# All units of two mixers as three fp32r products, Vector's long operations in pieces, first memory unnormed

### What does this kernel compute?

```python
for l in range(2):
    h = rms_norm(x, norm_mix_g[l])
    a_x, a_y, m_u, m_o, m_i, m_f, xa_q, gate_pre = split_columns(h @ w_in[l])
    xa_c = causal_dwconv(a_x, conv_rg_w[l], conv_rg_b[l])
    y_rg = rg_lru(xa_c, ...) * gelu(a_y)          # gates, decay, scan
    y_ml = mlstm_branch(m_u, m_o, m_i, m_f, ...)  # conv, silu, q, k, v, decayed scores
    mem_n = rms_norm(mem, mem_norm_g[l])
    y_xa = memory_attention(xa_q, mem_n, w_kv[l])
    gates = sigmoid(gate_pre + b_merge[l])        # 3 branches x 1024
    x = x + (gates[0] * (y_rg @ w_br_rg[l]) + gates[1] * (y_ml @ w_br_ml[l])
             + gates[2] * (y_xa @ w_br_xa[l])) @ w_out[l]
    x = x + (swiglu if l == 0 else moe_swiglu)(rms_norm(x, ...))
```

### What does the change do?

The queries, the heads' gates and the merge gates become `from_parts` units. Their high parts get buffers of their own, and their remainders are written over the weights in the ring, so that the slot stays held until the unit's matmuls are done. The activations' high part moves over the loaded memory (`memT`), and the second merge gate over the normalised activations (`hT`), which nothing reads any more. On VectorE and ScalarE the convolutions, the gate rows, the reciprocal and the scan are interleaved with the splits, the reciprocal in four pieces. TensorE computes the values (mlv) right after the first gate (rga), and the scores and values of the heads stand one unit further apart. In the first layer the memory is split without its norm, `mem` times its gain; the factor of each token is applied to the keys and values afterwards, and the sum of squares follows the second memory unit. The memory is loaded in four pieces after the vectors, and loaded again during the first feed-forward for the second layer.

```diff
         self.half_of[name] = len(self.halves)
         self.halves += [(self.u[name], name, m) for m in range(2)]
         self.consumed += [("used", len(self.halves) // 2), self.released[-1]]
-        self.released[-1] = ("split", len(self.halves))
+        if not in_place:
+            self.released[-1] = ("split", len(self.halves))
...
     p = Plan()
-    p.out("msum")
     for l in range(2):
         for j in range(8):
+            if (l, j) == (0, 2):
+                p.out("msum")
...
         for j in range(4):
             p.unit("w_in", l * 32 + 16 + j, "qa", l, j)
+            p.split(("qa", l, j), in_place=True)
         for n, (kind, j) in enumerate(MEM_SLOTS):
             p.unit("w_in", l * 32 + {"o": 12, "ay": 4}[kind] + j, kind, l, j)
+            p.split((kind, l, j), in_place=True)
             if 2 <= n < 2 + HEADS:
...
             p.unit("w_in", l * 32 + 20 + j, "gt", l, j)
+            p.split(("gt", l, j), in_place=True)
...
         mem_parts = {"x_hi": tiles(part_at(21504, 23552)), "x_lo": tiles(part_at(6144, 8192))}
-        mix_parts = {"x_hi": tiles(part_at(18480, 20528)), "x_lo": tiles(part_at(32816, 34864))}
+        mix_parts = {"x_hi": tiles(part_at(4096, 6144)), "x_lo": tiles(part_at(32816, 34864))}
+        heads_w = {"w_hi": mix_w["w_lo"]}
...
             _, name, _ = plan.halves[h]
             at = FFN[name[1]] if name[0] in ("w1", "w3", "w2") else {"kv": mix_w, "ax": mix_w, "mu": mix_w}.get(name[0], dil)
+            if name[0] in ("qa", "o", "ay", "gt"):
+                if which == "w_lo":
+                    return ring_parts[:, plan.halves[h][0] % NS, :].rearrange("p (k c) -> p k c", k=KD)[:, :, plan.halves[h][2] * P:
+                                                                                                          (plan.halves[h][2] + 1) * P]
+                at = gt_w if name[0] == "gt" else heads_w
             if name[0] == "br" or name[0] == "wout" and name[1] < 2:
...
                     expert_unit(x, n // MOE_UNITS, n % MOE_UNITS)
 
-            for to, of in FIRST_LOADS:
-                sp.dma_start(to, of).then_inc(first_loaded, 16)
-            bring(0, plan.moe_u)
+            sp.dma_start(vecs[:, :], a["vecs"]).then_inc(vecs_loaded, 16)
+            for q in range(4):
+                sp.dma_start(memT[:, 2 * q:2 * q + 2, :], a["memT"][:, 2 * q:2 * q + 2, :]).then_inc(mem_loaded[q], 16)
+            bring(0, 1)
+            sp.dma_start(mats[:, :], a["mats"]).then_inc(mats_loaded, 16)
+            bring(1, plan.moe_u)
             for i in range(NS):
                 how, count = plan.released[plan.moe_u - NS + i]
                 sp.wait_ge(RELEASES[how], count)
...
 
+            def memory_sums():
+
+                b = bank("msum")
+                pe.wait_ge(mats_loaded, 16)
+                pe.wait_ge(mem_added, 1)
+                pe.matmul(b[:, 0:T], ones, sq_mem[:, 0, :], start=True, stop=True)
+                for m in range(TT):
+                    mm = pe.matmul(b[:, T + m:T + m + 1], sq_mem[:, 0, m * P:(m + 1) * P], ones[:, 0:1], start=True, stop=True)
+                mm.then_inc(bank_full, 1)
+
             def mixer(l):
                 for j in range(8):
...
                 for j in range(4):
-                    columns(take("qa", l, j), lambda k: hT[:, k, :], ("qa", l, j))
+                    from_parts(("qa", l, j), mix_parts)
 
                 for n, (kind, j) in enumerate(MEM_SLOTS):
-                    columns(take(kind, l, j), lambda k: hT[:, k, :], (kind, l, j))
+                    from_parts((kind, l, j), mix_parts)
                     if n < HEADS:
...
                     blocks(w, lambda k: xc[:, k, :], (name, l))
+                    if name == "rga":
+                        w = take("mlv", l).rearrange("p (k c) -> p k c", k=KD)
+                        evacuated(pe, "mu", l, 3)
+                        for g in range(4):
+                            b = bank("mlv", l, g)
+                            for m in range(TT):
+                                for k in range(2):
+                                    mm = pe.matmul(b[:, m * UC:(m + 1) * UC],
+                                                   mu_pad[:, 2 * g + k, PAD + m * P:PAD + (m + 1) * P], w[:, 2 * g + k, :],
+                                                   start=(k == 0), stop=(k == 1))
+                            mm.then_inc(bank_full, 1)
                 for name in ("mlq", "mlk"):
                     w = take(name, l)
...
 
                 for j in range(12):
-                    columns(take("gt", l, j), lambda k: hT[:, k, :], ("gt", l, j))
-                    if ML_FIRST <= j < ML_FIRST + HEADS:
-                        ml_score(l, j - ML_FIRST)
-                    if ML_FIRST + 2 <= j < ML_FIRST + 2 + HEADS:
-                        ml_value(l, j - ML_FIRST - 2)
+                    from_parts(("gt", l, j), mix_parts)
+                    if j in ML_SCORES:
+                        ml_score(l, ML_SCORES.index(j))
+                    if j in ML_VALUES:
+                        ml_value(l, ML_VALUES.index(j))
...
-                            split_high(h)
+                        split_high(h)
                     if i == 2:
                         square(2 * l)
                     if i == KV_NORM:
...
                              lambda b: b[:, :].rearrange("p (k t) -> p k t", k=2), "ax", l, j)
-                act.wait_ge(abs_f, l + 1)
-                act.activation(rows[3], rows[2], ACT.Exp, scale=-1.0).then_inc(exp_f, 1)
+                first, end = mix_halves(l)
                 for j in range(4):
+                    next_half(first, 16 + j, 0, end)
                     copy(qxa[:, 2 * j:2 * j + 2, :], None, "qa", l, j)
+                    next_half(first, 16 + j, 1, end)
+                    if j == 1:
+                        act.wait_ge(abs_f, l + 1)
+                        act.activation(rows[3], rows[2], ACT.Exp, scale=-1.0).then_inc(exp_f, 1)
...
                     if kind == "o":
                         gated(l, kind, j, ACT.Sigmoid, ogate[:, 2 * j:2 * j + 2, :])
                     else:
                         gated(l, kind, j, ACT.Gelu_apprx_tanh, ygelu[:, 2 * j:2 * j + 2, :])
                     if 1 <= n < 1 + HEADS:
                         take_over(("mem", l, n - 1))
+                    next_half(first, 20 + n, 1, end)
                     if n < HEADS:
...
-                for name, to, bias_name in (("rga", ra, "rg_b_a"), ("rgx", ib, "rg_b_x")):
+
+                def block_gates(name, to, bias_name):
                     for g in range(4):
...
+                         "mlv", l, g)
+                act.wait_ge(conv_ml, l + 1)
+                act.activation(cml, cml, ACT.Silu).then_inc(silu_ml, 1)
+                block_gates("rgx", ib, "rg_b_x")
+                act.wait_ge(tanhed, l + 1)
                 for k in range(KD):
                     c = 8 * l + k
                     last = act.activation(ra[:, k, :], ra[:, k, :], ACT.Exp, scale=softp[:, 1, c:c + 1])
                 last.then_inc(decay, 1)
-                for g in range(4):
...
+                for h in range(first, first + NW):
+                    split_high(h, fresh=True)
                 for j in range(12):
                     if j == 0:
                         act.wait_ge(a_ready, l + 1)
-                    if j == 8:
-                        act.wait_ge(rg_done, l + 1)
+                    gt_half(first, j, 0)
                     g, q = j // 4, j % 4
                     two_biased(lambda m: gates[g][:, 2 * q + m, :], ("gt", l, j), ACT.Sigmoid,
...
-                    if ML_FIRST <= j < ML_FIRST + HEADS:
-                        ml_exps(l, j - ML_FIRST)
+                    if j in ML_SCORES:
+                        ml_exps(l, ML_SCORES.index(j))
+                    gt_half(first, j, 1)
+                    if j in ML_VALUES:
+                        ml_den(l, ML_VALUES.index(j))
+                    if j == 1:
+                        act.wait_ge(rg_s, l + 1)
+                        act.activation(pages[17], pages[17], ACT.Sqrt, scale=2.0).then_inc(rg_root, 1)
                     if j == 9:
+                        act.wait_ge(rg_done, l + 1)
                         for k in range(KD):
...
                     prepare(N_FFN0, plan.half_of["wout", 0, 0])
 
-            act.wait_ge(first_loaded, 16 * len(FIRST_LOADS))
+            act.wait_ge(vecs_loaded, 16)
             act.wait_ge(init_done, 1)
+            act.activation(warm[:, :], eps_t[:, :], ACT.Exp)
+            for k in range(KD):
+                act.wait_ge(mem_loaded[k // 2], 16)
+                act.activation(mem_parts["x_hi"][:, k, :], memT[:, k, :], ACT.Copy,
+                               scale=vec("mem_norm_g", 0)[:, k:k + 1]).then_inc(h_hi, 1)
+            for to, of in SMALL_LOADS:
+                act.dma_start(to, of).then_inc(small_loaded, 16)
+            split_high(mix_halves(0)[0])
+            split_high(mix_halves(0)[0] + 1)
```

(207 more changed lines are left out.)

72 lines of the change are left out of this document (30 added, 42 removed), and 2 rows, old and new, of the table PARTS.

### What does the profiler show before the change?

How to read it: one execution, slowest core, us unless ns; L and a number is a source line. 1 busy time by engine, 2 the same in 40 slices (tenths; PEclk the granted TensorE clock), 3 DMA queues, 4 the chain that set the end, 5 groups by cost and what they waited for, 6 DMA issues and landing times. The chain is left out here.

```text
span 2915.8 us, 42341 instructions
## 1 busy us (share of the span) xinstructions
PE 2870.4 (98%) x17664; PEld 2583.3 (89%) x17664; DVE 1980.1 (68%) x2306; ACT 1580.8 (54%) x1928; POOL 64.5 (2%) x76
## 2 busy tenths in 40 slices
PE   7999999999999999999999999999999999999998
PEld 7888899999988898888888888888889999789998
DVE  5534376664452466899999999999977564644664
ACT  5234354444333344778777777777764444544443
POOL 1000010001100010000000000000000000000000
PEclk9999999999999998999999999999999999999999
DMA  6434355555434354899999999999965578124552
GB/s 238 146 122 146 114 191 184 181 184 187 160 116 139 117 173 150 309 343 375 344 360 360 352 368 343 377 343 355 362 258 188 181 180 225 63 78 154 183 179 87
DMA packets 92849, 649.82 MB, mean 223 GB/s; under 512 B 10243, under 2 KB 13571, under 8 KB 14568
## 3 DMA queue, kind: packets, MB, share of 16 engines
q1 hardware_dynamic: 91184, 643.93, 62.5%
q10 hardware_dynamic: 1464, 3.07, 0.3%
HBM read 645.52 MB, written 1.44 MB: 222 GB/s over the span
## 5 line engine op out<-in xcount | busy, mean ns | idle before, releaser
L2374 DVE TENSOR_TENSOR parts<-ring,parts 128x1024 fp32r<-128x1024 f32 x672 | 815.2, 1223 | 80.2 <-ACT parts L1710 31.6
L1710 ACT ACTIVATE parts<-ring 128x1024 fp32r<-128x1024 f32 x672 | 711.2, 1061 | 207.5 <-PE O L1250 139.2
L1987 DVE TENSOR_TENSOR parts<-ring,parts 128x1024 fp32r<-128x1024 f32 x396 | 487.7, 1238 | 419.2 <-ACT parts L1418 418.6
L843 PE MATMUL O<-parts,parts 128*128 128x256 f32 x2592 | 738.1, 285 | 13.7 <-POOL parts L1905 9.3
L844 PE MATMUL O<-parts,parts 128*128 128x256 f32 x2592 | 733.1, 283 | 0.0
L845 PE MATMUL O<-parts,parts 128*128 128x256 f32 x2592 | 732.6, 283 | 0.0
L1418 ACT ACTIVATE parts<-ring 128x1024 fp32r<-128x1024 f32 x396 | 416.4, 1058 | 564.4 <-PE O L845 445.8
L843 PEld LDWEIGHTS O<-parts,parts 128*128 128x128 f32 x2592 | 496.0, 191 | 19.0 <-DVE parts L1987 7.7
L844 PEld LDWEIGHTS O<-parts,parts 128*128 128x128 f32 x2592 | 496.1, 191 | 0.3
L845 PEld LDWEIGHTS O<-parts,parts 128*128 128x128 f32 x2592 | 495.9, 191 | 0.0
L1248 PE MATMUL O<-parts,parts 128*128 128x512 f32 x896 | 352.7, 394 | 1.5 <-issue 1.5
(11 more groups left out here) (312 smaller groups left out, 3084.2 us busy)
## 6 DMA issues: line engine op xcount, KB each, us to landing
ring<-in_moe_w SPq DMA_DIRECT2D x336, 1024.0 KB, 5.0
ring<-in_ffn_w SPq DMA_DIRECT2D x108, 1024.0 KB, 4.9
ring<-in_w_in SPq DMA_DIRECT2D x96, 1024.0 KB, 4.9
ring<-in_w_kv SPq DMA_DIRECT2D x16, 1024.0 KB, 5.3
ring<-in_w_out SPq DMA_DIRECT2D x12, 1024.0 KB, 4.9
ring<-in_w_br_rg SPq DMA_DIRECT2D x8, 1024.0 KB, 4.9
ring<-in_w_br_xa SPq DMA_DIRECT2D x8, 1024.0 KB, 4.8
ring<-in_w_br_ml SPq DMA_DIRECT2D x8, 1024.0 KB, 4.9
```

What stands on the lines that cost most here:

```text
L843: pe.matmul(out, hi, x_hi, start=start, stop=False, skip_group_check=True)
L1710: act.activation(moe_w["w_hi"][h % NWE], ring[:, u % NS, (h % 2) * 1024:(h % 2 + 1) * 1024], ACT.Copy)\
L1987: dve.tensor_tensor(part(h, "w_lo"), half_of_unit(h), part(h, "w_hi"), ALU.subtract).then_inc(w_lo, 1)
L2374: dve.tensor_tensor(moe_w["w_lo"][h % NWE], ring[:, u % NS, (h % 2) * 1024:(h % 2 + 1) * 1024], moe_w["w_hi"][h % NWE], ALU.subtract).then ...
```

### How fast was the old version?

| what | value |
|---|---|
| time, median of 3 | 2918.93 us (2917.63 to 2919.34) |
| the profiled execution's own time | 2917.56 us |
| its span in the trace | 2915.8 us |
| TensorE busy | 2870.4 us, 98% |
| VectorE busy | 1980.1 us, 68% |
| ScalarE busy | 1580.8 us, 54% |
| GpSimd busy | 64.5 us, 2% |
| DMA, mean | 223 GB/s |

### What happened to the run time?

The edit saved 2.3% of the run time.

The changed kernel takes 2851.64 us (median of 4, 2851.14 to 2852.21) against 2919.14 us: ratio 0.9766, 95% interval 0.9750 to 0.9783, so 67.5 us less. The profiled execution has a span of 2849.4 us, 66.4 us less.

What follows compares the result with a forecast made beforehand. The prediction took TensorE to bound the kernel nearly everywhere. From 2919 us it took 67 us for the units and 8 us for the start, and added 12 us of waits: 2856 us, range 2840 to 2882 us.

Steps and rivals of the forecast that it cites:

- The bound: Nearly everywhere in the kernel: TensorE bounds it, busy all 20 us of a first-mixer slice at full granted clock.
- The price of one unit: 48 converted units in both layers' mixers: 6.97 us plain against 5.58 us as three products, 1.39 us each, 67 us less.
- The waits: Both layers' mixers: VectorE, busy 65 to 75 per cent, fits on average; 12 us of waits allowed.
- a way to slower: Converted units: VectorE's fixed order delays each by about 1.8 us; 48 cost 86 us, giving about 2930 us; chance slower 0.03.
- The start: Kernel start: with unnormed memory the first product comes at 11 to 12 us, not 19.3 us; 7 to 9 us less.

### Why was the prediction right, and which terms were off?

**The bound, and the main cause.** The change turns 48 weight units of the two mixers from plain fp32 into three fp32r products. The prediction said that TensorE bounds the kernel, and that a unit in three fp32r products takes it less time than in plain fp32. That is shown. With all 48 converted units put back to plain matmuls, their splits gone with them and everything else kept, the kernel took 2909.2 us; with them converted it takes 2851.6 us. The form of the units is 57.6 of the 67.5 us gained. TensorE was busy 105.6 of 105.6 us in the queries and heads' gates before, and 89.9 of 89.9 us after, so the units themselves became shorter and no wait was removed there. With only half of them put back (one execution) the time was 2880.9 us, 29.3 us more, so the savings of the two halves add up.

The Trainium skill, page "FP8 and Floating Point Precision", section "TensorE Precision Notes", says that true fp32 takes four passes through the array, one for each pair of high and low parts. The traces agree that the ratio lies in this direction: a plain unit of 16 matmuls takes 6.90 us, and 48 products of the same width 5.73 us. If each of the three products were one such pass, three quarters of 6.90 us would be an estimate of 5.18 us by that page; the measured unit is above it.

**The price of one unit: the step that was mis-sized.** The prediction had 6.97 us against 5.58 us, so 1.39 us a unit and 67 us. Measured are 1.27 us a unit, 61.0 us less of busy TensorE in the four stretches from the gate inputs to the block gates and from the merge gates to the head sums (both against the same kernel with these units plain; the stretches themselves are 58.9 us shorter, as 2.1 us of waits are new in them). Both readings were edge errors. A run of 128 records in 27.89 us includes the tail of the last one; from the first start to the start of the next work it was 27.73 us, 6.93 us a unit. And 172 records in 20 us include two that had begun before the stretch, since a product lasts 0.28 us and the next starts 0.118 us later; 48 x 0.118 is 5.65 us. With 6.93 and 5.65 us the term comes to 48 x 1.28 = 61 us. Start to start one converted unit measured 5.73 us, one plain unit 6.90 us.

**The waits: too large, by 10 us.** The prediction allowed 12 us because VectorE would be 65 to 75 per cent busy with only three halves ahead. It was 67 and 70 per cent busy, and TensorE waited nothing in the queries and heads' gates and 1.0 and 1.1 us in the merge gates of the two layers, where the kernel before had idled 0.8 us in each. But the fear was well founded, and it is the pieces and their places that made it empty: with the same work on VectorE, but the convolutions, the reciprocal and the scan each in one bunch beside the converted units, the kernel took 2923.5 us, 71.9 us more, so the whole gain was gone. TensorE then stopped four times in layer 0, 27.8 us in all, and worked at the half clock behind these stops, which added 7.5 us; layer 1 did much the same. The prediction had named a way to slower of nearly this size (2930 us, by 1.8 us of delay at each of the 48 units); the sizes are near each other, but the path is another, a few long stops and the clock behind them. Most of the new order's worth is thus in making the conversion possible; with the units plain it earned only 1.3 and 1.2 us, in the merge gates.

**The start: right in size, by another path.** The first layer's memory is now split unnormed, so that the first product need not wait for its norm. Predicted were a first product at 11 to 12 us and 8 us less. The first product came at 13.86 us, just 5.5 us earlier: the prediction gave the landing of the first weights no time of its own, and they landed only at 11.5 us and were still to be split. The rest came from a steady start: the products no longer stopped and went behind GpSimd's remainders, and the granted clock was up from 17.9 us instead of 32.0 us. The 46th product starts at 32.0 us before and at about 21.1 us after, 11 us earlier. Some was given back: by a clock that fell for about 3.5 us near 70 us, by the sums of squares that now stand among the products (0.8 us), and by some 1 us that I did not trace. At the gate inputs 7.5 us were left. With the old start alone put back the kernel took 2861.8 us, 10.2 us more, and reached the gate inputs 9.4 us later; its trace also has a fall of the clock.

The errors went opposite ways: 6 us too much gain for the units, 10 us too much cost for waits. That the forecast of 2856 us lies within 5 us of the time is in part luck. With 1.3 + 1.2 us from the order and 2.5 us lost elsewhere (1.9 us of them behind 2226.3 us, where one stretch of 31 us has a granted clock of 0.94 against 1.00 before), 2919.1 - 61.0 + 2.1 - 2.5 - 7.5 + 2.5 comes to 2852.7 us.

### What carries over to other kernels?

Where one engine is busy all the time, time a unit of its work from its start to the start of the next work: counts in a stretch take in what overlaps its edges, and 2 records in 172 moved this forecast by 3 us. When work moves onto a second engine, ask for its longest run of other work between two deliveries, not for its share of busy time: at under 70 per cent busy, runs of 9 to 13 us in one piece cost 72 us, the same ones in pieces between the splits left about 1 us of waits a layer. Count deliveries that nothing buffers too: 16.3 of the 55.6 us of stops were for a head's output, not for a split. A new order that earns little alone (2.5 us here) can still be what makes another change pay.

### What did the runs show of the hardware?

A stop of TensorE costs more than itself. In the kernel with VectorE's work in bunches, after a wait of 9.08 us, the next products came 0.21 us apart instead of 0.12 us for some 3 us, at a granted clock of 0.56 in that stretch of 5 us; after 4.5 us of waiting the same was seen from 208.0 to 212.6 us. Products 0.21 us apart are those of the 1.2 GHz level; the stretch also holds part of the wait and the first products at the full clock. Over layer 0, stops of 27.8 us went with stretches 34.8 us longer, and TensorE was busy 7.5 us longer for the same matmuls.

The Trainium skill, page "TensorE: Matmul & The Clock Gate", Part 1, says that the idle state of the array's clock is the half rate and that sustained work releases it; the trace agrees, with 0.50 granted from 305 to 310 us, behind a wait of 8.3 us.

A short stutter went either way. At the first units of the normalised activations TensorE waits 1.0 us for GpSimd in the traces before and after alike; before, the clock stayed at 1.00, after, it was 0.91 and 0.75 in two stretches of 5 us. A microsecond or two of difference between two traces may be no more than this.
